# The sample's row of v: 64 TensorE products in the V stage, or sums on VectorE

### Which function is being tuned?

```
z = rmsnorm(h, g_mix) @ w_in                   # q, k, v, u, vc = split(z)
v = v.reshape(B, L, SB_HEADS, HEAD_DIM)        # 8 heads of 128, 1024 columns
...
a = stick_breaking weights of every earlier position
o_sb = einsum('bhqk,bkhd->bqhd', a, v)         # strictly causal: s < t
```

### Which lines change?

The 64 products with `xs_pair`, that buffer, bank 4's use for it, and both copies by `take_v_sample` go. In their place VectorE sums the row from the weights as loaded, in fp32: behind each split of a v job it runs two operations (`add_row`), one for each k tile: the 128x512 block of the unit times the sample's column of x (`xs[:, k]`, one value per partition), added to the row so far. The row now has 128 partitions, one partial sum per feature lane, and the products with ones at the end add over all 128 in place of two. Each of the operations waits for itself on VectorE. What waits for what changes with it: a v unit's ring slot is given back when the row addition of its second job is done (`row_added`), not its split; ScalarE's take of the last block waits for the whole job; VectorE copies the sample's column out of `x_mine` in place of three copies into `xs_pair`, waiting for POOL, which fills `x_mine`.

```diff
--- before.py
+++ after.py
...
@@ -125,9 +124,11 @@
 
 def release(kind, i):
 
+    if kind == "v":
+        return "row_added", 2 * i + 2
     if kind == "ple":
         return "w_lo_done", PLE_FIRST + 4 * (i // 2) + 3 + i % 2
-    if kind in ("k", "v", "gate", "up", "down"):
+    if kind in ("k", "gate", "up", "down"):
         return "w_lo_done", 2 * SPLIT.index((kind, i)) + 2
     if kind == "os":
         return "os_ready", 2 * i + 2
...
@@ -187,10 +188,8 @@
             x_hi = sb("x_hi", [P, KT, COLS], F32R, early)
             x_lo = sb("x_lo", [P, KT, COLS], F32R, early)
 
-            xs_pair = sb("xs_pair", [P, 2 * KT + PAIR_SPARE], F32R, early)
-
         late_ring = sb("late_ring", [P, LATE_SLOTS, UNIT])
-        sb("pad_x", [P, 2 * KT * COLS + 2 * KT + PAIR_SPARE - LATE_SLOTS * UNIT - 2 * JOB])
+        sb("pad_x", [P, 2 * KT * COLS - LATE_SLOTS * UNIT - 2 * JOB])
         splits = sb("splits", [P, 2 * JOB_SLOTS + 2, JOB], F32R)
         with ExitStack() as first:
             x_raw = sb("x_raw", [P, X_TOGETHER, 2, COLS], where=first)
...
@@ -260,6 +259,7 @@
         r_tok = sb("r_tok", [P, SLOT_CHUNKS])
         h_sq = sb("h_sq", [P, 4, WIDE])
         r_own = sb("r_own", [P, 1])
+        xs = sb("xs", [P, KT])
         r_cm = sb("r_cm", [P, MINE])
         r_sb = sb("r_sb", [P, MINE])
         r_ffn = sb("r_ffn", [P, 1])
...
@@ -682,7 +681,10 @@
 
             def take_v(a):
                 for s in range(SLOT_CHUNKS):
-                    act.wait_ge(v_ready, SLOT_CHUNKS * a + s + 1)
+                    if s < SLOT_CHUNKS - 1:
+                        act.wait_ge(v_ready, (SLOT_CHUNKS - 1) * a + s + 1)
+                    else:
+                        act.wait_ge(job_used, JOBS // 2 + (JOBS // 4) * (a + 1))
                     act.activation(v_tok[:, s, a * 512:(a + 1) * 512], banks[:, s, :], ACT.Copy,
                                    scale=r_tok[:, s:s + 1]).then_inc(v_tok_done, 1)
 
...
@@ -860,6 +862,24 @@
                 src = unit_slot(i)[:, half * JOB:(half + 1) * JOB]
                 dve.tensor_tensor(w_low(job), src, w_high(job), ALU.subtract)\
                     .then_inc(w_lo_done, 1)
+                if unit[0] == "v":
+                    add_row(unit[1], half, src)
+
+            def add_row(j, half, src):
+
+                row = vs_rows[j // 4][:, 0:512]
+                for kk in range(2):
+                    k = 4 * (j % 4) + 2 * half + kk
+                    block = src[:, kk * 512:(kk + 1) * 512]
+                    if k == 0:
+                        ins = dve.tensor_scalar(row, block, xs[:, 0:1], None, ALU.mult)
+                    else:
+                        ins = dve.scalar_tensor_tensor(out=row, in0=block, scalar=xs[:, k:k + 1], in1=row,
+                                                       op0=ALU.mult, op1=ALU.add)
+                    if kk == 0:
+                        chained(ins)
+                    else:
+                        chained(ins, row_added)
 
             dve.wait_ge(gain_in, 16)
             for i in range(X_PIECES):
...
@@ -871,10 +891,8 @@
                 if i in (0, 3):
                     split_low(i // 3)
             dve.wait_ge(x_lo_done, KT)
-            pairs = xs_pair[:, 0:2 * KT].rearrange("p (k a) -> p k a", a=2)
-            dve.tensor_copy(pairs[:, :, 0:1], x_hi[:, :, PROMPT:PROMPT + 1]).then_inc(pair_done, 1)
-            dve.tensor_copy(pairs[:, :, 1:2], x_lo[:, :, PROMPT:PROMPT + 1]).then_inc(pair_done, 1)
-            dve.tensor_copy(xs_pair[:, 2 * KT:], x_hi[:, 0, 0:PAIR_SPARE]).then_inc(pair_done, 1)
+            dve.wait_ge(x_mine_done, KT)
+            chained(dve.tensor_copy(xs[:, :].unsqueeze(2), x_mine[:, :, CHUNK:CHUNK_COLS]), xs_done)
 
             for i in range(1, X_PIECES):
                 if i == 4:
...
@@ -1038,11 +1056,6 @@
                     dve.scalar_tensor_tensor(out=o[:, hd, :], in0=o[:, hd, :],
                                              scalar=gain_out[:, first + hd:first + hd + 1], in1=r[:, :],
                                              op0=ALU.mult, op1=ALU.mult).then_inc(done, 1)
-
-            def take_v_sample(a):
-
-                dve.wait_ge(job_used, JOBS // 2 + (JOBS // 4) * (a + 1))
-                dve.tensor_copy(vs_rows[a][0:2, 0:512], vs_ps[0:2, :]).then_inc(vs_read, 1)
 
             def scale_v_sample():
                 dve.wait_ge(vs_turned, 1)
...
@@ -1084,7 +1097,7 @@
             oc = lambda n: lambda: take_oc(n)
             value = lambda n: lambda: weigh_page(n)
             first = {1: (take_q_rows,), 2: (lambda: exponents(0),), 3: (scale_vn,),
-                     4: (lambda: take_v_sample(0), gate_mixed), 5: (normalise_cm, oc(0), exponents_sample), 6: (oc(2),),
+                     4: (gate_mixed,), 5: (normalise_cm, oc(0), exponents_sample), 6: (oc(2),),
                      7: (oc(4), value(4))}
             middle = {1: (centre,), 2: (lambda: keep(1),), 3: (lambda: exponents(1),), 5: (value(0),),
                       6: (oc(3), value(2)), 7: (value(5), oc(5), value(6))}
...
@@ -1102,7 +1115,6 @@
                 for step in last.get(j, ()):
                     step()
             take_oc(6)
-            take_v_sample(1)
             dve.wait_ge(r_sb_done, 1)
             normalise_group(o_sb, r_sb, 0, sb_done)
             scale_v_sample()
...
@@ -1361,8 +1373,6 @@
                 a, first_k = j // 4, 4 * (j % 4) + 2 * part
                 job = 2 * HEADS + 2 * j + part
                 pe.wait_ge(w_lo_done, job + 1)
-                if j == 0 and part == 0:
-                    pe.wait_ge(pair_done, 3)
                 for kk in range(2):
                     k = first_k + kk
                     w_h, w_l = (w[:, kk * 512:(kk + 1) * 512] for w in (w_high(job), w_low(job)))
...
@@ -1377,15 +1387,8 @@
                         rows_of = slice(s * P, (s + 1) * P)
                         mm = three(banks[:, s, :], (x_hi[:, k, rows_of], x_lo[:, k, rows_of], w_h, w_l),
                                    k == 0, k == KT - 1)
-                        if k == KT - 1:
+                        if k == KT - 1 and s < SLOT_CHUNKS - 1:
                             mm.then_inc(v_ready, 1)
-                    if k == 0:
-                        pe.wait_ge(*((vs_read, 1) if a else (q_done, HEADS)))
-                        if not a:
-                            pe.wait_ge(u_done, HEADS)
-                    for w in (w_h, w_l):
-                        mm = pe.matmul(vs_ps, xs_pair[:, 2 * k:2 * k + P], w,
-                                       start=k == 0 and w is w_h, stop=k == KT - 1 and w is w_l)
                 mm.then_inc(job_used, 1)
 
             pe.wait_ge(built, 1)
...
@@ -1436,15 +1439,15 @@
             mm.then_inc(av_ready, 1)
 
             pe.wait_ge(o_sq_done, 1)
-            pe.wait_ge(vs_read, 2)
+            pe.wait_ge(u_done, HEADS)
             group_sums(sb_sum_wide, cm_tmp_wide).then_inc(sb_sum_ready, 1)
             oc_unit(OC_LAST)
 
 
-            pe.wait_ge(vs_read, 2)
+            pe.wait_ge(row_added, 2 * V_UNITS)
             for hd in range(HEADS):
-                mm = pe.matmul(vs_turned_ps[:, hd:hd + 1], vs_rows[hd // 4][0:2, hd % 4 * P:(hd % 4 + 1) * P],
-                               ones[0:2, 0:1], start=True, stop=True)
+                mm = pe.matmul(vs_turned_ps[:, hd:hd + 1], vs_rows[hd // 4][:, hd % 4 * P:(hd % 4 + 1) * P],
+                               ones[:, 0:1], start=True, stop=True)
             mm.then_inc(vs_turned, 1)
 
             def sum_h(m):
```

More of the change, by code:

```diff
@@ L35 @@
 MASKED = -1e30
-PAIR_SPARE = P - 2
 OWN = PROMPT // CORES
@@ L355, in build @@
         pair_ps = banks[:, 6:8, 0:HALF]
-        vs_ps = banks[:, 4, :]
         vs_turned_ps = banks[:, TILE_BANKS - 1, 0:HEADS]
@@ L419, in build @@
         x_hi_done, x_mine_done, x_sq_done = sem("x_hi_done"), sem("x_mine_done"), sem("x_sq_done")
-        x_lo_done, pair_done = sem("x_lo_done"), sem("pair_done")
+        x_lo_done, xs_done, row_added = sem("x_lo_done"), sem("xs_done"), sem("row_added")
         w_hi_done, w_lo_done = sem("w_hi_done"), sem("w_lo_done")
@@ L434, in build @@
             "vn_done", "vn_tok_done", "gated", "cm_sq_done", "r_cm_done", "cm_done"))
-        v_tok_done, vs_read, vs_turned, v_s_done = (sem(n) for n in ("v_tok_done", "vs_read", "vs_turned", "v_s_done"))
+        v_tok_done, vs_turned, v_s_done = (sem(n) for n in ("v_tok_done", "vs_turned", "v_s_done"))
         o_done, o_sq_done, r_sb_done, sb_done = sem("o_done"), sem("o_sq_done"), sem("r_sb_done"), sem("sb_done")
@@ L458, in build @@
             "hidden_turned", "down_turned", "sig_turned", "last_sum_ready"))
-        slot_freed = {"gated": gated, "w_lo_done": w_lo_done, "job_used": job_used, "q_ready": q_ready, "u_ready": u_ready,
+        slot_freed = {"row_added": row_added, "gated": gated, "w_lo_done": w_lo_done, "job_used": job_used, "q_ready": q_ready, "u_ready": u_ready,
```

### What does the profiler show before the change?

One profiled execution on the slowest core, in us unless ns is written; L12 is line 12 of the kernel. 1 busy time (PEld: TensorE's weight loads), 2 busy tenths in 40 slices (PEclk: granted clock), 3 DMA queues, 4 the chain that ended last, 5 costly groups with the idle time before them and its releaser, 6 DMA issues.

```text
span 887.6 us, 12021 instructions; the slowest of 8 cores (877.3 to 887.6 us)
## 1 busy us (share of the span) xinstructions
PE 838.3 (94%) x5016; PEld 651.7 (73%) x5016; DVE 519.9 (59%) x595; ACT 427.2 (48%) x496; POOL 43.9 (5%) x64
## 2 busy tenths in 40 slices
PE   3979999999999899999999999999997999996998
PEld 3979999999778788899755555555543555543898
DVE  4722222112366423413799899887878787775775
ACT  4621111112432310102787777776666776664674
POOL 4220000000011201000000000000000000000000
PEclk9999999999999999989999999999999999998999
DMA  8683445555233534799899999999999999999791
GB/s 258 218 275 139 152 167 191 191 192 192 97 118 119 196 122 162 255 326 327 284 342 342 346 328 344 340 345 331 344 342 343 335 338 340 346 331 347 267 350 66
DMA packets 36790, 231.82 MB, mean 261 GB/s; under 512 B 5824, under 2 KB 6592, under 8 KB 10496
## 3 DMA queue, kind: packets, MB, share of 16 engines
q1 hardware_dynamic: 33264, 220.00, 72.4%
q0 software_dynamic: 2752, 8.93, 3.0%
q10 hardware_dynamic: 720, 2.12, 0.8%
HBM read 229.97 MB, written 1.07 MB: 260 GB/s over the span
## 4 chain that ended last, share of the span: by engine, by line
PE 69%; DMA 24%; DVE 4%; ACT 2%; issue 1%; SPq 0%; ACTq 0%
PE banks L1196 34%; DMA late_ring<-w_units 13%; PE banks L1224 10%; PE banks L1232 10%; PE banks L1347 6%; DMA ring<-w_units 4%; DMA middle_ring<-w_units 3%; PE banks L1190 2%; DVE splits L861 2%; DMA x_raw<-x_t 2%; PE banks L1387 2%; ACT splits L614 1%; PE banks L1282 1%; PE banks L1533 1%; PE banks L1429 1%
## 5 line engine op out<-in xcount | busy, mean ns | idle before, releaser
L861 DVE TENSOR_TENSOR splits<-late_ring,splits 128x1024 fp32r<-128x1024 f32 x127 | 151.9, 1222 | 31.7 <-ACT splits L614 30.2
L614 ACT ACTIVATE splits<-late_ring 128x1024 fp32r<-128x1024 f32 x127 | 130.5, 1056 | 50.3 <-DMA late_ring<-w_units 27.1
L1196 PE MATMUL banks<-splits,f_hi 128*65 128x512 f32 x472 | 147.9, 394 | 2.4 <-DVE splits L861 2.3
L614 ACT ACTIVATE splits<-ring 128x1024 fp32r<-128x1024 f32 x87 | 90.6, 1054 | 102.6 <-PE banks L1387 72.1
L861 DVE TENSOR_TENSOR splits<-ring,splits 128x1024 fp32r<-128x1024 f32 x87 | 104.9, 1221 | 50.6 <-ACT splits L614 47.4
L1224 PE MATMUL banks<-x_hi,splits 128*128 128x258 f32 x512 | 88.1, 290 | 14.6 <-DVE splits L861 13.9
L1196 PEld LDWEIGHTS banks<-splits,f_hi 128*65 128x65 f32 x472 | 62.7, 136 | 47.7 <-DVE splits L861 6.2
L1232 PE MATMUL banks<-x_mine,ring 128*128 128x112 f32 (+1 forms) x768 | 91.4, 280 | 6.4 <-DMA ring<-w_units 5.8
L1232 PEld LDWEIGHTS banks<-x_mine,ring 128*128 128x128 f32 x768 | 90.0, 197 | 6.7 <-DMA ring<-w_units 6.0
L1196 PE MATMUL banks<-splits,f_lo 128*65 128x512 f32 x236 | 92.8, 393 | 0.0
L861 DVE TENSOR_TENSOR w_lo_late<-late_ring,w_hi_late 128x1024 fp32r<-128x1024 f32 x61 | 73.3, 1222 | 20.8 <-ACT w_hi_late L614 19.5
(11 more groups left out here) (230 smaller groups left out, 1204.3 us busy)
## 6 DMA issues: line engine op xcount, KB each, us to landing
late_ring<-w_units SPq DMA_DIRECT2D x102, 1024.0 KB, 26.2
ring<-w_units SPq DMA_DIRECT2D x89, 1024.0 KB, 10.7
middle_ring<-w_units SPq DMA_DIRECT2D x14, 1024.0 KB
x_raw<-x_t SPq DMA_DIRECT2D x4, 516.0 KB, 15.0
x_raw<-x_t ACTq DMA_DIRECT2D x3, 516.0 KB, 13.2
ring<-w_units SPq DMA_DIRECT2D x2, 512.0 KB, 10.2
h<-x_own SPq DMA_DIRECT2D x1, 520.0 KB, 8.7
y_t<-y SPq DMA_DIRECT2D x4, 130.0 KB, 3.0
```

Of the source, the lines that this page charges most:

```text
L614: act.activation(w_high(job), src, ACT.Copy).then_inc(w_hi_done, 1)
L861: dve.tensor_tensor(w_low(job), src, w_high(job), ALU.subtract)\
L1196: mm = pe.matmul(acc, s, m, start=first and n == 0, stop=last and n == 2, **kw)
```

### What were the times without the change?

| | us |
|---|---|
| runs shown | 888.66, 889.13, 946.08 (median 889.13) |
| profiled execution | 889.29 |
| its span, slowest core (core 1) | 887.6 |
| spans of the eight cores | 877.3 to 887.6 |
| TensorE busy on core 1 | 838.3 (94%) |
| VectorE busy | 519.9 (59%) |
| ScalarE busy | 427.2 (48%) |
| GpSimd busy | 43.9 (5%) |
| read from HBM | 229.97 MB, 260 GB/s over the span |

### What happened to the run time?

Change in run time: -1.3%.

The kernel before took 888.93 us (median of 4 runs), the changed kernel **876.95 us** (873.88 to 879.3): a ratio of 0.9866, 95% interval 0.9840 to 0.9892, so 9.6 to 14.2 us less. The forecast was 876.8 us, in a range of 870.5 to 884.0. The profiled execution of the changed kernel took 873.88 us.

The account below looks back on a forecast made before the run. The prediction took TensorE to bound the V stage, whose end starts the weight stream that sets the finish. From 889.29 us, -14.88 - 2.65 - 1.81 + 2.2 + 2.9 + 1.8 = -12.4 gave 876.8 us, range 870.5 to 884.0.

Parts of the forecast that it names:

- The 64 products, -14.88 us: TensorE, V stage: 32 pairs of products at 0.465 us, all on the path, so removing them saves 14.88 us.
- The wait for the copy, -2.65: TensorE's wait for VectorE's copy of the sample's row, queued behind the last key page, goes: 2.65 us saved.
- the low clock, -1.81: The 14 products slowed by a lower granted clock behind the copy's wait return to usual times: 1.81 us saved.
- An addition at 0.78 us: VectorE: each of 32 row additions takes 0.78 us with its wait for itself; bounds 0.68 and 0.97.
- The new wait at the transposes, +2.2: Transposes of vn between v jobs 6 and 7: TensorE waits 2.2 us for the second exponents.
- The new wait at the channel sums, +2.9: After job 8, TensorE waits 2.9 us at the channel sums for the square of the gated product.
- The low clock behind it, +1.8: Behind the channel sums' wait the clock falls again, costing 1.8 us; a clock that holds would give 875.0.
- Costs nothing: The remaining row additions, later return of ring slots, and the changed copies add no time on the path.
- No new waits: Rival 1: gathers land faster and the additions hide, so only the savings are left: 870.0 us; chance 12%.
- Longer waits: Rival 2: slowest gathers ahead of both waits and additions at 0.86 us, contention with GpSimd possible: 883.5 us; chance 18%.
- Given back downstream: Rival 3: the weight stream ends when it ends, so the time stays at 889 us; chance 8%.
- VectorE as the bound: Rival 4: serial additions bound the kernel; at 2.3 us each the gain is gone, at 3.0 us 894.6; chance 4%.

Follow-up runs that it names:

- the two kernels with four buffers: Four key-page buffers in place of two, in the kernel before with its 64 products kept (885.07 us) and in the changed kernel (871.05 us).
- no_row: The changed kernel without 30 of the 32 row additions, ring slots given back by the splits: 874.06 us.
- four_buffers: The changed kernel with four buffers for the key pages in place of two, so later pages are gathered earlier; all additions kept: 871.05 us.
- the second profile: The changed kernel run again unaltered, on the chip of the later follow-up runs: 875.50 us, ratio 0.9847.
- double_row: The changed kernel with every row addition made twice, 64 operations instead of 32: 886.29 us in one execution, without an interval.
- pairs_back: The changed kernel with the 64 products put back on TensorE into bank 4, read by nobody, the additions kept: 887.19 us.
- half_pairs: The kernel before without the low part of the sample's weights, so 32 of the 64 products go: 882.62 us.

### Why the prediction came out, point by point

**The 64 products, -14.88 us: held.** 14.71 us between the two kernels with four buffers.

**The wait for the copy, -2.65, and the low clock, -1.81: held on the core that was read, not on all.** The copy's wait was 1.51 to 2.85 us on the eight cores (mean 2.26), and the clock fell behind it on three. Their sum on the mean is 150.14 - 147.04 = 3.1 us, not 4.5.

**An addition at 0.78 us: held**, but for the first of each half, 0.51 with its wait and not 0.78. The 30 others are of even length, here those of the second half (the first half's took 742 to 752 ns):

```profile
L877 DVE SCALAR_TENSOR_TENSOR e_x<-ring,xs,e_x x15: 743/750/754, 275.4 to 341.1; 128x512 f32<-128x512 f32 x15
```

On the wait of an operation for the one before, page 0's product to its sum is 1.26 us again, the sum to page 1's product 1.14. The Trainium skill, "VectorE: DVE Perf Modes", section "The DRAIN you can't avoid", measured no extra cost of a semaphore on eight copies, and says too that a next operation that is not held starts earlier. By the first, which the prediction weighed, both distances would be alike, and the trace disagrees a second time; the shorter distance agrees with the second. No run tried the additions without that wait.

**The new wait at the transposes, +2.2: too large.** Core 0 waited 1.12 us there (1.11 to 1.15 on all cores), and 0.39 one step earlier, at the variance sums (mean 0.62 on the eight cores), which the prediction did not name. Counted from the start of its stage, TensorE reached the transposes 0.8 us later than forecast, 0.39 of it that earlier wait; and the second exponents ended 0.35 us earlier, 0.27 of it the cheaper first operation. The place and the cause were right: no_row takes both waits away, and so does four_buffers, so they need the additions and page 2's late gather together. The prediction had named a gather that makes TensorE wait elsewhere as a sign of being wrong. The variance sums are such a place, missed in the path and small in size.

**The new wait at the channel sums, +2.9: right in size, less so in cause.** 2.72 us on core 0, mean 2.17. The prediction put two operations ahead of page 5 into its line, but without any the wait is 2.02: the split ahead of page 5 then waits for ScalarE instead. It is page 7's gather that stands there, and four buffers end the wait.

**The low clock behind it, +1.8: the step that failed.** On core 0 the clock fell and cost about 1.6 us (the sums 2.45 us where other cores take 2.04, 24 products 6.75 where 5.50 to 5.68 are usual); on the seven other cores, and on all eight of the second profile, it held. The argument was that a longer wait brings the same fall. TensorE's channel sums and the granted clock (behind the five busy times) over 5.5 us from there, first core 0, then core 1 of the same execution:

```profile
294.29:299.79 5.50, 5.50 (x25) 4.83 (x26) 5.36 (x11) 2.22 (x6) 0.00 (x0) 0.69 0.30 105
```

```profile
291.17 2.04 PE L1202 MATMUL banks<-cm_tmp,ones 128*128 128x112 f32 x16 [2.85 <-ACT cm_tmp L721]
```

```profile
291.17:296.67 5.50, 5.50 (x32) 4.82 (x33) 5.36 (x11) 2.22 (x6) 0.00 (x0) 1.00 0.39 123
```

2.85 us of wait and full speed, beside 2.72 and a fall. The branch "a clock that holds would give 875.0" was the commoner one. On the mean of the cores there are 0.2 us of low clock where 1.8 was forecast, 1.8 of waits at the first two places where 2.2 was, and 2.17 at the channel sums where 2.9 was; against that, 3.1 was saved at the copy where 4.5 was forecast, so the errors cancel in part. With these the sum for the stage is -14.71 - 3.1 + 1.76 + 2.17 + 0.2 = -13.7 us, where 13.3 less was measured and 12.4 forecast. The time fell by 12.0 us, somewhat less than the stage; that it lies within 0.2 us of 876.8 is luck.

**"Costs nothing": held.** TensorE waited for no ring load in the stage, and for VectorE only at the variance sums and the transposes.

**The rivals.** No new waits (870.0): not so, but four_buffers makes it true, at 871.05. Longer waits: the two gathers took 5.09 and 6.03 us, the additions 0.75. Given back downstream: the table above speaks against it. VectorE as the bound: at 1.56 us per addition, in double_row, the stage was still 3.7 us shorter than before. Of the contention in rival 2, GpSimd's gather issues show a side, first in an idle stretch of VectorE, then beside VectorE's product of a page that starts at 282.81:

```profile
252.21 0.97 POOL L547 DMA_INDIRECT pages<-cache_k,rows  x1 [0.66 <-DVE z_s L983]
...
283.16 1.68 POOL L547 DMA_INDIRECT pages<-cache_k,rows  x1 [10.93 <-DVE z_s L983]
```

The Trainium skill, "SBUF — State Buffer", section "Who interferes with whom", says that a VectorE instruction with two SBUF inputs contends with a GpSimd one that reads SBUF, and that the order of issue decides which is blocked. The trace agrees: VectorE's product began first and stays at 1.22 us, and GpSimd's instruction is the longer one. No addition on core 0 stood beside a gather between the first page and the channel sums, so what one would cost there no run shows.

### What carries over to other kernels?

Work moved from a full engine to one that is half idle costs what it delays, not what it takes: the same additions cost 2.0 us of stage on the mean (2.6 where the clock held) where late gathers already held VectorE back, and 0.3 where they did not. So look first for the wait that the moved work would lengthen; here more buffers for the pages gave another 4 to 6 us and made the move nearly free. And read a stage on all cores: the slowest core of one execution carried two terms (a fall of the clock before, and one after) that most cores did not have.

### What was not expected of the hardware?

Among waits of 2 to 3 us, the length does not tell whether the granted clock falls behind: at the channel sums it fell on core 1 of pairs_back after 1.90 us (0.69 over the next 5.5 us) and held on core 1 of the changed kernel after 2.85. Behind the copy it fell on 3 of 8 cores before and 8 of 8 in half_pairs; behind the wait at the channel sums on 5 of 8 in pairs_back, 3 of 8 in no_row, 1 of 8 in double_row, and 1 of 8 and 0 of 8 in two executions of the changed kernel. What decides it stays open; without the wait, in the kernels with four buffers, every core had the same stage to 0.03 us. That the whole spread between the cores in this stage, 3 us before, goes with the late gathers was not expected either.
